# A query stage ordered by block, with the first unit's experts chosen in it

## Chip, cores and metric

The kernel runs on one core of one Trainium2 chip. The metric is the device time of one execution in microseconds (us). Differences are read against the kernel before. The engines are TensorE (PE, with its weight loads PEld), the vector engine (DVE), ScalarE (ACT), GpSimd (POOL) and SyncE (SP); SP and POOL issue the DMAs.

## What is computed

One layer of a decoder trunk for 512 prompt tokens and 8 sample tokens: two token mixers (an S5 branch and a Mamba-2 branch), an output projection, and a channel mixer that looks up experts by product keys. This case is about the last part. Per token and head (8 heads):

```
qv = (xb @ w_query).reshape(128, 8, 2, 128)
s  = einsum('thsd,hskd->thsk', qv, keys)          # two score rows of 128 per head
sv, si = top_k(s, 16)                             # 16 of each half
cand = sv[:, :, 0, :, None] + sv[:, :, 1, None, :]
fv, fi = top_k(cand.reshape(128, 8, 256), 16)     # 16 of the 256 sums: the experts
g   = softmax(fv)
act = gelu(einsum('thkd,td->thk', expert_down[eidx], xb)) * g
out = einsum('thk,thkd->td', act, expert_up[eidx])
```

xb is the normalised residual h2 of a block of 128 tokens; expert_down and expert_up have 16384 rows of 4 KB each.

## The kernel before

The program is a row of stages (`program`), each one block of hand-written instruction lists, one for each engine, that wait on semaphores; a stage begins when all engines have left the one ahead. The prompt is four blocks of 128 tokens. Blocks 0 and 1 go through the mixers in the stages ahead (`stage_front`, `stage_ssd`). Blocks 2 and 3 and the samples go through them inside the expert stage, as the stream `front()` that each engine advances a beat at a time between its expert work (`next(late, None)`).

`stage_query` does the output product of blocks 0 and 1 (`out`, 16 matmuls of 512 columns a block, line 1628), the residual and the normalisation of both blocks on DVE (lines 1694 to 1714, with a square and a root on ACT), three sample updates (`sample`, lines 1680 and 1685), the transposes of the tokens (line 1641) and of the sub-keys (line 1660), the queries of head 0 for both blocks (line 1650) and their scores (line 1502), which ACT stores (lines 1517 and 1518). SP stores the residual x1 of both blocks and h2 of block 1 to a scratch in memory. Line 1720 copies block 0's h2 to PSUM (`hb`), where the expert products read it.

`stage_peer` is the expert stage. Its work goes by unit: a unit is one head of one block (32 of them, and the samples). For each unit DVE chooses 16 experts for every token (`topk`, lines 2656 to 2705, 28 instructions; ACT does the Exp, line 2069), POOL gathers their rows of expert_down, 128 rows of 4 KB in one indirect DMA (`gather_down`, line 2031), DVE multiplies each gather with h2 (`products`, line 2715), ACT does the gelu (line 2074), POOL gathers the rows of expert_up (`gather_up`, line 2054) and PE adds them (`add`, line 2376). Gathers of expert_down go round a ring of ten buffers: the eleventh waits until the products of the first two have been read. At the start DVE's list reads `topk(0)`, `topk(1)`, `products(0)`. POOL's list begins with two memsets, a select and an iota (lines 2008 to 2012), which PE and DVE wait for.

On PE `front()` begins with head 1 of blocks 0 and 1 (the query products, line 2408, and its scores), then the input projection's pieces. Weights come in pieces of 1 MB through four slots; SP loads a piece (`load(p)`, line 1936) when the slot's last user is done. Piece 1, the first of the input projection, goes where head 0's query weights lay. ACT evacuates the input projection (line 2112) and begins the convolution (line 2115), DVE ends it (line 2762).

## Time and profile before

| | |
|---|---|
| median of 3 runs | 2028.26 us (2025.93 to 2031.54) |
| the profiled execution | 2033.01 us, of which the span of the trace is 2031.2 |
| busy, share of the span | PE 61%, DVE 68%, ACT 21%, POOL 52% |
| DMA | 696.11 MB, mean 343 GB/s |
| gathers (POOL's queue) | 149760 packets, 545.33 MB, 68.2% of 16 engines' span |
| loads and stores (SP's queue) | 109330 packets, 148.91 MB, 21.9% |

The busy shares are means over stages with different limits. The query stage runs from 438.4 to 484.3 us of the span, the expert stage from there to the end.

### The profile page before, as it was taken

What the parts mean: (1) busy time and instruction counts of PE and PEld (TensorE: products, weight loads), DVE (VectorE), ACT (ScalarE), POOL (GpSimd) and SP (SyncE); (2) the same over time, 40 slices, a digit from 0 to 9 for tenths busy, and PEclk for the clock granted to TensorE, in tenths of its full rate; (3) what the DMA queues carried; (4) which work ended last, traced back from release to release, by engine and by line L of the source; (5) the groups of instructions that cost most, each with busy time, mean ns of one, the idle gap of its engine ahead of it and who ended that gap; (6) DMA issues with size and microseconds to landing.
All of it is one profiled execution on the core that took longest, in us unless ns stands there. A gap on an engine that the chain in (4) does not pass through costs nothing.

```text
span 2031.2 us, 20955 instructions
## 1 busy us (share of the span) xinstructions
PE 1236.7 (61%) x6679; PEld 733.5 (36%) x6679; DVE 1377.2 (68%) x3357; ACT 432.3 (21%) x924; POOL 1059.3 (52%) x1104
## 2 busy tenths in 40 slices
PE   5999998598678777666376758822325323222344
PEld 3766666466556445444153325500001000000000
DVE  3999932666778655678866675667777776777631
ACT  4113443512333212233100112201101110110000
POOL 1022210001636655666655665667776777777773
PEclk9999999799788888787698869965666556566557
DMA  9366663556989999999999999999999999999996
GB/s 300 118 207 199 209 229 86 199 187 216 398 313 385 402 396 396 404 402 400 409 397 398 381 405 391 393 401 410 394 409 364 408 409 410 410 409 409 399 409 248
DMA packets 260312, 696.11 MB, mean 343 GB/s; under 512 B 23727, under 2 KB 109831, under 8 KB 259103
## 3 DMA queue, kind: packets, MB, share of 16 engines
q0 software_dynamic: 149760, 545.33, 68.2%
q1 hardware_dynamic: 109330, 148.91, 21.9%
q8 instruction: 54, 0.88, 0.2%
q10 hardware_dynamic: 1112, 0.53, 0.1%
q14 instruction: 56, 0.46, 0.1%
HBM read 685.74 MB, written 9.08 MB: 342 GB/s over the span
## 4 chain that ended last, share of the span: by engine, by line
DMA 29%; POOL 15%; PE 11%; DVE 10%; issue 9%; ACT 1%; DVEq 1%; POOLq 0%; ACTq 0%
DMA arena<-in_expert_up_dram,rows 21%; POOL arena L2054 8%; DMA arena<-in_expert_down_dram,expert 8%; POOL arena L2031 7%; PE ps L2376 6%; DVE arena L2715 5%; PE ps L2408 3%; PE ps L2384 1%; DVE arena L2762 1%; PE ps L2587 1%; DMA arena<-in_expert_up_dram,sample 1%; PE ps L1502 0%; DVEq L2656 0%; DVE arena L2663 0%; DVE arena L2662 0%
## 5 line engine op out<-in xcount | busy, mean ns | idle before, releaser
L2715 DVE CUSTOM_DVE_ANT_0 arena<-arena,ps 128x1024 f32<-128x1024 f32 x512 | 612.2, 1219 | 282.2 <-DMA arena<-in_expert_down_dram,expert 271.7
L2376 PE MATMUL ps<-arena 128*32 128x512 f32 x2048 | 369.6, 857 | 619.3 <-DMA arena<-in_expert_up_dram,rows 619.3
L2054 POOL DMA_INDIRECT arena<-in_expert_up_dram,rows x512 | 490.6, 958 | 304.5 <-issue 142.5
L2031 POOL DMA_INDIRECT arena<-in_expert_down_dram,expert x512 | 492.1, 961 | 209.8 <-issue 144.7
L2376 PEld LDWEIGHTS ps<-arena 128*32 128x32 f32 x2048 | 75.3, 137 | 844.7 <-issue 843.0
L2408 PE MATMUL ps<-arena 128*128 128x264 f32 (+1 forms) x1344 | 331.7, 407 | 32.1 <-ACT arena L2113 20.2
L2408 PEld LDWEIGHTS ps<-arena 128*128 128x128 f32 x1344 | 268.1, 203 | 104.0 <-issue 22.5
L736 PE MATMUL ps<-arena 128*128 128x256 f32 (+1 forms) x640 | 156.4, 401 | 0.8 <-ACT arena L541 0.8
L736 PEld LDWEIGHTS ps<-arena 128*128 128x128 f32 x640 | 123.4, 197 | 35.8 <-issue 13.6
L2074 ACT ACTIVATE arena<-arena 128x8 f32<-128x8 f32 x65 | 13.5, 208 | 576.7 <-DVE arena L2715 576.5
L470 POOL TENSOR_TENSOR arena<-arena 128x512 f32<-128x512 f32 x16 | 20.6, 1287 | 181.2 <-DVE arena L1111 181.2
L2008 POOL MEMSET arena<- 128x1024 f32 x1 | 1.0, 956 | 107.8 <-POOLq L2978 107.8
L2074 ACT ACT_TABLE_LOAD x43 | 55.2, 1283 | 0.8
L2587 PE MATMUL ps<-arena 128*128 128x256 f32 (+1 forms) x192 | 44.7, 390 | 0.0
L2084 ACT ACTIVATE arena<-ps 32x32 f32<-32x32 f32 x64 | 13.8, 216 | 144.9 <-PE ps L2356 138.1
L2715 DVE DVE_READ_ACCUMULATOR2_ANT arena<- 128x1 f32 x520 | 43.0, 83 | 0.0
L2069 ACT ACT_TABLE_LOAD x32 | 41.1, 1283 | 1.4 <-PEq L2978 0.9
L2069 ACT ACTIVATE arena<-arena 128x16 f32<-128x16 f32 x33 | 10.1, 307 | 146.2 <-DVE arena L2683 146.2
L2735 DVE TENSOR_TENSOR arena<-ps,arena 128x1024 f32<-128x1024 f32 (+1 forms) x4 | 4.9, 1219 | 53.6 <-PE ps L2376 53.1
L2663 DVE MAX8 arena<-arena 128x8 f32<-128x128 f32 (+1 forms) x99 | 33.6, 339 | 7.3
L2587 PEld LDWEIGHTS ps<-arena 128*128 128x128 f32 (+1 forms) x192 | 29.8, 159 | 17.8 <-issue 8.4
L1354 PE MATMUL ps<-arena 128*128 128x256 f32 x128 | 30.4, 403 | 7.5 <-DVE arena L1436 7.5
(472 smaller groups left out, 1764.8 us busy)
## 6 DMA issues: line engine op xcount, KB each, us to landing
arena<-in_w_in_dram SPq DMA_DIRECT2D x42, 1024.0 KB, 17.4
arena<-in_w_ada_dram SPq DMA_DIRECT2D x32, 512.0 KB, 5.9
arena<-in_w_query_dram SPq DMA_DIRECT2D x16, 1024.0 KB, 17.0
arena<-in_w_ada_dram SPq DMA_DIRECT2D x8, 1024.0 KB, 18.0
arena<-in_w_ada_final_dram SPq DMA_DIRECT2D x16, 512.0 KB, 4.9
arena<-in_expert_down_dram,expert POOLq DMA_INDIRECT x512, 12.5
arena<-in_expert_up_dram,rows POOLq DMA_INDIRECT x512, 12.3
out_dram<-arena SPq DMA_DIRECT2D x13, 512.0 KB, 3.3
```

What stands on the lines that cost most here:

```text
L470: G.tensor_tensor(sr, part[0], part[1], ALU.subtract).then_inc(s_sr, 1)
L736: last = mm(ps[:, 5 + n % 2, 0:wd], w, hA[:, k, 0:wd], start=(k == 0), stop=(k == KD - 1))
L1354: last = mm(ps[:, 4 + m % 4, 0:HA], brw[:, k, m * P:(m + 1) * P], cv[:, k, 0:HA], start=(k == 0), stop=(k == KD - 1))
L2031: G.indirect_dma_start(U[i], None, down, bass.IndirectOffsetOnAxis(ap=at, axis=0))\
L2054: G.indirect_dma_start(V_at(n, j), None, up, bass.IndirectOffsetOnAxis(ap=at, axis=0))\
L2069: SE.activation(w[par], fv, ACT.Exp, bias=ssum[:, 1:2], accum_out=ssum[:, 0:1]).then_inc(s_exp, 1)
L2074: SE.activation(gel[n % 2], dots[n % 2], ACT.Gelu).then_inc(s_gelu, 1)
L2376: last = mm(ps[32 * j:32 * j + 32, c, :], Z[:, j, m, :], V_at(n, 4 * half + j)[:, c * 512:(c + 1) * 512], start=(p % 4 == 0 and m == 0), s ...
L2408: last = mm(ps[:, bank[name, i, j], 0:n], weights(name, i)[:, k, j * P:(j + 1) * P], moving[:, k, 0:n], start=(k == 0), stop=(k == (3 if f ...
L2587: last = mm(ps[0:n, 2 + i, 0:256], mg[:, k, part], weights("wo", j)[:, k, :], start=(k == 0), stop=(k == KD - 1))
L2663: done(V.max(vals[:, 8:16], rep))
L2715: V.tensor_tensor_reduce(U[i], U[i], row, 1.0, 0.0, ALU.mult, ALU.add, dots[n % 2][:, j:j + 1]).then_inc(s_uused, 1)
```

## The change

It reorders the query stage by block and moves work across the border of the two stages.

- Unit 0's experts are chosen in the query stage. The instruction list of `topk` becomes a function `choose`, unchanged, which DVE calls there behind block 0's scores and ahead of block 1's normalisation; ACT does its Exp there. Its buffers become a class `Choice`. `stage_peer` no longer calls `topk(0)`; DVE raises the semaphores by hand instead.
- Sample 2's update, the scale's row and the copy of h2 to PSUM move ahead of that, behind block 0's normalisation.
- On PE block 1's output product is cut into pieces (k 0 to 2, 3, 4, 5 to 7) around block 0's transposes, queries and scores; the sub-keys are transposed ahead of the tokens.
- Block 1's head 0 (token transposes, queries, scores) moves to the head of PE's and ACT's lists in the expert stage; the store of block 1's h2 moves to the head of SP's list there, and the first piece of weights waits for these queries.
- POOL's constants move to the query stage. In the expert stage POOL waits for that store and for the transposes ahead of its first `gather_up`.

```diff
@@ stage_query, SP: order of the stores @@
             store(0)
             store(1)
-            sp.wait_ge(s_x1, 2)
-            sp.dma_start(keep_d[0:HA, :].rearrange("(b p) d -> p b d", p=P), x1).then_inc(s_kept, 16)
-            sp.wait_ge(s_h2, 2)
-            sp.dma_start(keep_d[HA:HA + P, :], h2[:, 1, :]).then_inc(s_kept, 16)
             store(2)
             sp.wait_ge(s_s9, 1)
             sp.dma_start(scale_d, scale9).then_inc(s_kept, 16)
-            sp.wait_ge(s_kept, 48)
+            sp.wait_ge(s_x1, 2)
+            sp.dma_start(keep_d[0:HA, :].rearrange("(b p) d -> p b d", p=P), x1).then_inc(s_kept, 16)
+            sp.wait_ge(s_kept, 32)
...
@@ stage_query, PE @@
-            tokens(0)
+            out(0, range(KD))
+            out(1, range(0, 3))
             pe.wait_ge(s_k, 16)
             for i in range(4):
...
+            pe.wait_ge(s_h2, 1)
+            for half in range(2):
+                pe.wait_ge(s_kT, 3 + half)
...
+            out(1, range(3, 4))
             pe.wait_ge(s_w[0], 16)
-            queries(0)
-            tokens(1)
-            queries(1)
-            pe.wait_ge(s_kT, 4)
-            pe.wait_ge(s_qT, 4)
-            Q.score(nc, ps, 0).then_inc(s_s, 1)
...
+            out(1, range(4, 5))
+            pe.wait_ge(s_qT, 2)
+            for t in range(2):
+                last = mm(ps[:, 4, t * P:(t + 1) * P], Q.qT[t][:, 0:P], kT[:, t, :], start=True, stop=True)
+            last.then_inc(s_s, 1)
+            out(1, range(5, KD))
@@ stage_query, DVE, in the loop over b @@
                 V.tensor_tensor(h2[:, b, :], h2[:, b, :], shift, ALU.add).then_inc(s_h2, 1)
-            sample(2)
-            dve.wait_ge(s_nine, 32)
...
+                if b == 0:
+                    sample(2)
+                    dve.wait_ge(s_nine, 32)
...
+                    V.tensor_copy(hb, h2[:, 0, :])
+                    dve.wait_ge(s_const, 1)
+                    V.tensor_copy(C.iota, integers["counting"])
+                    dve.drain()
+                    dve.wait_ge(s_srd, 1)
+                    choose(nc, dve, C, integers, [Q.scores(0, s) for s in range(2)], C.efb[0][:, 0, :], C.w[0],
+                           s_nmax, s_exp, 1)
+                    V.tensor_copy(integers["expert0"], C.efb[0][:, 0, :]).then_inc(s_top, 1)
@@ stage_peer, SP @@
+            sp.dma_start(keep_d[HA:HA + P, :], h2_one).then_inc(t_h2w, 16)
+            sp.wait_ge(t_oneq, 2)
             for p in range(1, 16):
                 load(p)
@@ stage_peer, POOL, gather_up(n) @@
+                if n == 0:
+                    pool.wait_ge(t_h2w, 16)
+                    pool.wait_ge(t_one, 2)
+                    pool.sem_inc(s_gatep, 1)
@@ stage_peer, PE, front() @@
+                for half in range(2):
+                    for k in range(4):
+                        kk = 4 * half + k
+                        last = nc.tensor.transpose(ps[:, 2 + half, k * P:(k + 1) * P], h2_one[:, kk * P:(kk + 1) * P], ident)
+                    last.then_inc(t_one, 1)
+                pe.wait_ge(t_onerd, 2)
+                for t in range(2):
+                    for k in range(KD):
+                        last = mm(ps[:, 2 + t, 0:P], Q.ring[0][:, k, t * P:(t + 1) * P], Q.h2T[:, k, P:HA],
+                                  start=(k == 0), stop=(k == KD - 1))
+                    last.then_inc(t_oneq, 1)
+                pe.wait_ge(t_oneqrd, 2)
+                for t in range(2):
+                    last = mm(ps[:, 4, t * P:(t + 1) * P], Q.qT[t][:, P:HA], Q.kT[:, t, :], start=True, stop=True)
+                last.then_inc(t_ones, 1)
                 for j in range(2):
                     product("q", 1, j, Q.h2T, HA)
@@ stage_peer, DVE @@
             late = front()
-            dve.wait_ge(s_const, 1)
-            done(V.tensor_copy(iota, iotai))
-            topk(0)
+            dve.sem_inc(s_top, 1)
+            dve.sem_inc(s_nmax, 1)
             topk(1)
```

How it moves the instructions shows in the built programs; the order counts a matmul once where the profile has two rows for it (of fp32 operands; a transpose is one in both). PE before, from the query stage's start (the first branch) to the expert stage's first products (behind the third; the second leaves the stage): output product, tokens of block 0 (L1641), keys (L1660), queries (L1650), tokens and queries of block 1, scores (L1502).

```order
L1620 UNCONDITIONAL_BRANCH
L1628 MATMUL ps<-arena 128x512 x32
L1641 MATMUL ps<-arena 128x128 x8
L1660 MATMUL ps<-arena 128x128 x16
L1650 MATMUL ps<-arena 128x128 x16
L1641 MATMUL ps<-arena 128x128 x8
L1650 MATMUL ps<-arena 128x128 x16
L1502 MATMUL ps<-arena 128x128 x4
L1547 UNCONDITIONAL_BRANCH
L2347 UNCONDITIONAL_BRANCH
L2408 MATMUL ps<-arena 128x256 x16
L1502 MATMUL ps<-arena 128x128 x4
```

PE of the change over the same stretch. L1714 is the output product, L1724 the keys, L1731 the tokens, L1739 the queries, L1745 the scores of block 0; L2502, L2507 and L2512 are block 1's transposes, queries and scores, and L2475 the products that were L2408.

```order
L1705 UNCONDITIONAL_BRANCH
L1714 MATMUL ps<-arena 128x512 x22
L1724 MATMUL ps<-arena 128x128 x16
L1731 MATMUL ps<-arena 128x128 x8
L1714 MATMUL ps<-arena 128x512 x2
L1739 MATMUL ps<-arena 128x128 x16
L1714 MATMUL ps<-arena 128x512 x2
L1745 MATMUL ps<-arena 128x128 x2
L1714 MATMUL ps<-arena 128x512 x6
L1633 UNCONDITIONAL_BRANCH
L2415 UNCONDITIONAL_BRANCH
L2502 MATMUL ps<-arena 128x128 x8
```

And behind that: queries and scores of block 1's head 0, then head 1's products and scores as before.

```order
L2507 MATMUL ps<-arena 128x128 x16
L2512 MATMUL ps<-arena 128x128 x2
L2475 MATMUL ps<-arena 128x256 x16
L1502 MATMUL ps<-arena 128x128 x4
L2475 MATMUL ps<-arena 128x256 x24
```

The output product now stands in four pieces, and 26 matmuls and transposes of block 1's head 0 that stood ahead of the border stand behind it, ahead of head 1's products.

POOL before, around the same border (the last branch enters the expert stage): the constants and the first gathers, L2031 of expert_down and L2054 of expert_up.

```order
L2978 ISA x2
L2004 UNCONDITIONAL_BRANCH
L2008 MEMSET arena 128x1024
L2009 MEMSET arena 8x128
L2010 AFFINE_SELECT arena<-arena 8x128
L2012 IOTA counting 128x16
L2031 DMA arena<-in_expert_down_dram,expert 128x1024 x16
L2054 DMA arena<-in_expert_up_dram,rows 128x1024 x8
```

POOL of the change, from the query stage's start: the constants, the branch that leaves the stage, the one that enters the next, and the gathers (L2087, L2114).

```order
L1664 UNCONDITIONAL_BRANCH
L1668 IOTA counting 128x16
L1669 MEMSET arena 128x1024
L1670 MEMSET arena 8x128
L1671 AFFINE_SELECT arena<-arena 8x128
L1633 UNCONDITIONAL_BRANCH
L3028 ISA
L2067 UNCONDITIONAL_BRANCH
L2087 DMA arena<-in_expert_down_dram,expert 128x1024 x16
L2114 DMA arena<-in_expert_up_dram,rows 128x1024 x8
```

The constants stand ahead of the border, and the sixteen gathers of expert_down are the first work behind it.

## Rows read from the trace of the kernel before

**Rows 1.** Stretches of the trace: us, busy of each engine, PEclk, DMA share, GB/s.

```profile
484.30:497.90 13.60, 11.06 (x47) 9.37 (x48) 9.64 (x41) 3.44 (x9) 1.69 (x4) 0.87 0.60 185
...
497.90:510.00 12.10, 9.38 (x51) 7.82 (x49) 10.40 (x38) 2.73 (x6) 9.27 (x10) 0.99 0.94 323
...
510.00:520.00 10.00, 2.11 (x5) 1.76 (x6) 8.79 (x19) 2.62 (x8) 7.08 (x8) 0.50 1.03 405
...
595.00:610.00 15.00, 13.64 (x78) 9.00 (x76) 13.34 (x44) 4.86 (x10) 6.13 (x7) 1.00 0.71 225
...
640.00:1530.00 890.00, 536.70 (x2949) 309.66 (x2948) 614.40 (x1510) 171.02 (x337) 579.20 (x602) 0.79 1.03 399
```

**Rows 2.** Order of time, query stage: start us, us, engine line op, idle before.

```profile
438.46 27.70 PE L1628 MATMUL ps<-arena 128*128 128x512 f32 x64 [2.30 <-PEq L2978]
...
452.55 1.23 DVE L1694 TENSOR_TENSOR arena<-ps,arena 128x1024 f32<-128x1024 f32 x1 [6.15 <-PE ps L1628]
...
458.26 1.22 DVE L1714 TENSOR_TENSOR arena<-arena 128x1024 f32<-128x1024 f32 x1
...
466.00 1.04 PE L1641 MATMUL ps<-arena 128*128 128x128 f32 x8
...
466.88 1.91 PE L1660 MATMUL ps<-arena 128*128 128x128 f32 x16
...
468.62 3.74 PE L1650 MATMUL ps<-arena 128*128 128x128 f32 x32
...
473.83 2.18 DVE L1680 SCALAR_TENSOR_TENSOR arena<-arena 128x128 f32<-128x128 f32 x8
...
478.89 1.21 DVE L1720 COPY ps<-arena 128x1024 f32<-128x1024 f32 x1
...
483.09 0.38 ACT L1518 ACTIVATE arena<-ps 128x256 f32<-128x256 f32 x1
```

**Rows 3.** Load of the sub-keys, by its tensor: issue and landing.

```profile
L1558 SPq DMA_DIRECT2D arena<-in_sub_keys_dram x1: 851/851/851, 442.4 to 442.4; - x1
...
DMA to landing us min/median/max: 16.1/16.1/16.1
```

**Rows 4.** The stretch in which the residual's store moves.

```profile
468.70:473.70 5.00, 3.66 (x33) 3.47 (x32) 2.62 (x4) 2.65 (x8) 0.00 (x0) 1.00 0.55 213
```

**Rows 5.** Order of time, the expert stage's first 27 us.

```profile
484.34 0.96 POOL L2008 MEMSET arena<- 128x1024 f32 x1 [107.77 <-POOLq L2978]
...
486.36 8.62 PE L2408 MATMUL ps<-arena 128*128 128x256 f32 x32 [3.59 <-POOL counting L2012]
...
486.60 0.30 DVE L2660 MAX8 arena<-arena 128x8 f32<-128x128 f32 x1
...
495.46 1.16 PE L1502 MATMUL ps<-arena 128*128 128x128 f32 x8 [0.47 <-ACT arena L2103]
...
496.84 0.17 DVE L2705 CAST expert<-arena 128x16 uint32<-128x16 f32 x1
...
497.34 0.29 DVE L2660 MAX8 arena<-arena 128x8 f32<-128x128 f32 x1 [0.33 <-ACT arena L1518]
...
497.99 1.16 POOL L2031 DMA_INDIRECT arena<-in_expert_down_dram,expert  x1 [11.68 <-DVE expert L2705]
...
511.22 0.93 POOL L2031 DMA_INDIRECT arena<-in_expert_down_dram,expert  x1 [0.89 <-DVE arena L2715]
```

**Rows 6.** The page's part 6: KB each, us to landing.

```profile
arena<-in_w_in_dram SPq DMA_DIRECT2D x42, 1024.0 KB, 17.4
```

**Rows 7.** Order of time: where two chains meet at a convolution.

```profile
541.06 1.22 DVE L2715 CUSTOM_DVE_ANT_0 arena<-arena,ps 128x1024 f32<-128x1024 f32 x1 [7.80 <-DMA arena<-in_expert_down_dram,expert]
...
546.71 0.60 ACT L2115 ACTIVATE arena<-arena 128x256 f32<-128x256 f32 x1
...
548.61 2.78 DVE L2762 SCALAR_TENSOR_TENSOR arena<-arena 128x256 f32<-128x256 f32 x6
...
595.53 2.80 DVE L2762 SCALAR_TENSOR_TENSOR arena<-arena 128x256 f32<-128x256 f32 x6 [9.52 <-ACT arena L2115]
```

More of the change, by code:

```diff
@@ L1518, in store, with __init__, take @@
         return nc.scalar.activation(self.mem(b + 2 * h * NK, 2 * NK), ps[:, 4, 2 * NK:4 * NK], ACT.Copy)
-def stage_query(nc, mem, sem, ps, A, O, mod_d, keep_d, scale_d):
+GATE = 8
+LAG = 4
+VR = 8
+class Choice:
+    def __init__(self, mem):
+        M = Map.Z
+        def take(*shape, rows=P):
+            nonlocal M
+            M += int(np.prod(shape))
+            return mem(M - int(np.prod(shape)), *shape, rows=rows)
+        self.Z = take(4, 8, 32)
+        self.sel = take(2 * PH, NS, rows=NS)
+        self.pick = take(NS)
+        self.s_rep = take(2, NK)
+        self.val, self.idxf = take(2, TOPK), take(2, TOPK)
+        self.cand, self.crep = take(TOPK, TOPK), take(TOPK, TOPK)
+        self.fij = take(2, TOPK)
+        self.oh = take(2 * TOPK, TOPK)
+        self.r01 = take(2, TOPK)
+        self.efb = [take(2, TOPK) for _ in range(2)]
+        self.actb = [take(2, TOPK) for _ in range(2)]
+        self.iota = take(TOPK)
+        self.fv = take(TOPK)
+        self.w = [take(TOPK) for _ in range(2)]
+        self.ssum = take(8)
+        self.dots = [take(GATE) for _ in range(2)]
+        self.gel = [take(GATE) for _ in range(2)]
+        self.acts = take(GATE)
+        self.sdiag = take(GATE, NS)
+        self.stat, self.rstd = take(1), take(1)
+        self.stat3, self.rstd3 = take(3), take(3)
+        self.tail = take(NCV, 11)
+        assert M <= Map.W, M
@@ L1544, in stage_query @@
     s_s, s_srd, s_s9, s_kept, s_dve = (sem("qy_" + n) for n in ("s", "srd", "s9", "kept", "dve"))
-    hparts = [(b, half) for b in range(2) for half in range(2)]
+    s_pc, s_const, s_nmax, s_exp, s_top = (sem("qy_" + n) for n in ("pc", "const", "nmax", "exp", "top"))
     with nc.Block() as block:
@@ L1622, in _, with out @@
             mm = nc.tensor.matmul
-            for b in range(2):
-                for k in range(KD):
+            def out(b, ks):
+                for k in ks:
                     if b == 0 and k in (4, 6):
```

215 lines of the change are left out of this document (99 added, 116 removed).

## Prediction

> **What bounds the kernel now.** I read the stretches of the trace first, since one mean over the span hides that the stages have different limits. In the long part of the expert stage the DMA engines are full: from 640 to 1530 us their share is 1.03 at 399 GB/s, with the vector engine at 614 of 890 us [rows 1]. There the kernel is as fast as its gathers, and only two things move its end: when that flow gets going, and how often it runs dry. So the start of the stage matters. From 484.3 to 497.9 us the engines moved 185 GB/s, from 497.9 to 510.0 323, and from 510 on about 405 [rows 1]. It also runs dry once more, from 595 to 610 us, at a share of 0.71 [rows 1].
>
> The order of time shows what sets this start. The query stage ends with ScalarE's last copy of scores (483.09 for 0.38 us) [rows 2]; 0.87 us later the expert stage begins (484.34) [rows 5]. The vector engine chooses for unit 0 from 486.60 to 497.01, and the first gather is issued at 497.99 [rows 5]. Unit 1 is chosen from 497.34, right behind TensorE's products and scores for head 1 (486.36 and 495.46) [rows 5]. Only then come unit 0's products: a vector engine's program is in order. Ten gathers fit the ring; the eleventh (511.22) waited for a product, not for a choice [rows 5].
>
> **The change, part by part.** Times are on the axis of the trace of before.
>
> *Query stage.* TensorE does block 0's output product as before (vector starts on it at 452.55) [rows 2]. One 512-column row of the profile costs 27.70/64 = 0.43 us [rows 2]; each matmul of the order is two such rows. The next six take 5.2 us, to 457.7. The keys land at 442.4 + 16.1 = 458.5 [rows 3], so there is a wait of 0.8 us; their transposes take 1.91 us [rows 2], to 460.4. ScalarE's copies of them end near 461.2 (its copies last about as long as the transposes, and begin 0.6 us behind; an estimate). Tokens take 1.04 [rows 2], the second half behind the last copy, to 461.8; two matmuls 1.7, behind which their copy hides: 463.5. Queries 3.74 [rows 2]: 467.2. Two more matmuls 1.7, two scores (half of head 1's 1.16 [rows 5]) and a copy of 0.38: scores stand at 470.1. On the vector engine block 0's rows end at 458.26 + 1.22 = 459.5 [rows 2]; behind them sample 2 and the scale take 478.89 - 473.83 = 5.1 us and the copy to PSUM 1.2 [rows 2], to 465.8. All of that lies in the wait for the scores; without this cover it would cost 6.3 us.
>
> From 470.1 the vector engine is the path. Choosing takes 497.0 - 486.6 = 10.4 us [rows 5], to 480.5; ScalarE's load of a table for Exp fits, since its result is wanted only after the index work, and the load back for the square root falls beside the square (worth 1.3 us, an estimate, if it doesn't). Block 1's output product was finished at about 475, so its normalisation runs at the chain's own pace: 459.5 - 452.5 = 6.9 us [rows 2], to 487.4. The residual stands 2.5 us into it, at 483.0; its store of 1 MB moves in the 5 us of [rows 4] and now ends the stage on the SP queue: 488.0. With 0.87 us between stages the expert stage begins at 488.9, **4.6 us later**.
>
> *First gathers.* GpSimd's constants (2.0 us, 484.34 to 486.36 [rows 5]) and unit 0's choice are gone from the head of the stage. The first gather comes about 0.8 us into it (before, 0.98 us lie between the choice's end and the gather), 489.7 instead of 497.99: **8.3 us earlier**. Ten go out by 502 ((511.22 - 0.89 - 497.99)/10 = 1.23 us apart); the eleventh still waits for unit 0's second product.
>
> *The choice of unit 1.* That product stands behind the choice of unit 1 on the vector engine, and so behind TensorE, which now begins with block 1's head 0. Transposes and copies 2.4 us, queries 4.4, copies and scores 0.9: 496.5. The first two terms are bounded by 1.8 and 3.74 (2.4 GHz throughout, the rates of the query stage) and 2.8 and 7.5 (1.2 GHz throughout, TensorE's part doubled). I take a part at the lower level, nearer the first bound, since TensorE has been idle for 14 us and before restarts in the same way: over 484.3 to 497.9 us the granted clock was 0.87 [rows 1], and head 1's products (486.36) took 8.62 us against 32 times 0.22, half of the 0.43 above, so 7.0 [rows 2, 5]. By 496.5 TensorE is warm, so these 7.0 us end at 503.5. The score is 0.5 us behind and the choice 497.34 - 495.46 = 1.9 us behind that [rows 5]: it begins at 505.9 instead of 497.34, **8.6 us later**. It has unit 0's choice ahead of it no more, but that was over before the scores came anyway (0.33 us of idle time in that row), so taking it away shortens nothing here.
>
> *What this carries.* Unit 0's products, the eleventh gather (511.22 + 8.6 = 519.8), ScalarE's gelu and the convolution's inputs behind it are all late by 8.6 us; the ten early gathers lie landed. Two chains meet at 548.61, at a convolution on the vector engine: the gathers of unit 1, for which it sat idle 7.80 us (541.06), and ScalarE's input of that convolution, ready at 546.71 + 0.60 = 547.3 [rows 7]. The first has room for most of 8.6 us; the second has 1.3. So 8.6 - 1.3 = **7.3 us** pass. Up to 595 the same loop (products, gelu, input, convolution) is what the vector engine waits for (9.52 us at 595.53 [rows 7]) and the DMA runs dry behind it [rows 1]; from there the full flow carries the delay to the end.
>
> *Off the path.* The new store of block 1's rows in the expert stage (0.5 MB, 1.3 us at 400 GB/s) replaces one in the query stage. GpSimd's wait for it and for two transposes is met 20 us before it is reached. The load of the input weights' first piece waits for head 0's queries: 495.8 instead of 484.34; see the third rival. Behind that wait on the SP queue stand all later pieces, and for them TensorE's projections.
>
> **Sum.** 4.6 (stage) + 7.6 (TensorE from the stage's start to head 1's products, 496.5 - 488.9) - 2.0 (the constants' wait) - 1.6 (8.62 against 7.0) = 8.6; less 1.3 of slack, 7.3 us. The profiled execution took 2033.01 us (span 2031.2 and 1.8 around it), so 2040.3 on its scale. It lies 4.7 above the median of the runs shown, 2028.26; on that scale the forecast is 2035.5.
>
> **Rivals.**
>
> *The early gathers carry their 8.3 us to the end: 2020.0.* For it: the flow is full later on, and ten gathers are 5.2 MB, 13 us of it. Against it: the ring holds ten rows and the eleventh waits for the choice of unit 1. It decides if that choice begins no later than before, at 497.3; by my sum TensorE is then in head 1's products. The Trainium skill, "DMA: Bandwidth & Descriptors", section "Rules for kernel authors", advises just this: issue the DMA early, compute, and wait for it late. No run here yet shows what that is worth in this stage. 0.13.
>
> *Only bytes count: 2032.1.* Here the ScalarE chain catches up and the gathers alone decide. Up to 520 before had moved 13.6 x 185 + 12.1 x 323 + 10 x 405 = 10.5 MB [rows 1], by 521.2 some 11.0. After has ten gathers (5.24 MB) and four pieces of weights (4.19): 9.4 MB, then an empty queue until the eleventh gather. 1.5 MB at 400 GB/s are 3.8 us. For it: the 7.80 us of idle time. Against it: the slack of 1.3 us at the same place. It decides if that slack is over 5 us. 0.20.
>
> *The choice is held up further: 2039.* ScalarE copies the first input product ahead of unit 1's Exp, and that product needs the late piece of weights. Such a piece takes 17.4 us in the median, mostly beside gathers [rows 6], and 5 to 6 when alone (an estimate, by the 5 us of [rows 4]). Issued at 495.8 it lands between 501 and 513; up to about 509 it costs nothing, at 513 it costs 4 us. A longer stretch at TensorE's lower clock adds up to 2. Middle: 3.5 more. 0.17.
>
> *Late by 5 to 10 us, as summed:* 0.50. About a third of it lies under 6.1 us.
>
> **How the numbers follow.** 0.3% is 6.1 us, about what a measurement of this kernel tells from no change. Slower by more: two thirds of 0.50, and 0.17: 0.50. Within: the rest of it and 0.20: 0.37. Faster: 0.13. The range leaves out the first rival and the far end of the third: 2027 to 2041. The likeliest case's own is 2033 to 2038.
>
> **What would show it.** The expert stage begins near 489, its first gather near 490, ten gathers stand on GpSimd and then a gap of 15 us or more; unit 1's choice begins near 506; the convolution at 548.6 moves to about 556, waiting for ScalarE. I am wrong if the eleventh gather is issued before 512, or if the vector engine waits at that convolution for a gather and not for ScalarE.

## The result

The changed kernel takes 2035.84 us (median of 7 runs, 2034.54 to 2037.69), the kernel before 2028.18 (7 runs, 2024.65 to 2031.54): a ratio of 1.0039, 95% interval 1.0027 to 1.005. It is slower by 7.7 us. The forecast was 7.3. The sum behind it is right only in part, as the sections below show: by the end of unit 1's choice the delay was 4 us larger than forecast, and some of it was given back later, which was not forecast.

The profiled execution of the change took 2035.51 us (span 2033.7). Its trace can't be laid straight over that of before, since all of it stands earlier: the output product of the query stage begins at 432.09 us, before at 438.46 [rows 2], though the stages ahead are the same code. So times of the change are read from 432.09 on; adding 6.37 puts them on the axis of before. From that point to the end the change takes 1601.63 us, before 1592.75: 8.9 us more.

The stretches of the change, the first five at the same distance from the query stage as those of [rows 1], the last one its first 200 us. The columns are those of [rows 1]: us, busy time of PE, PEld, DVE, ACT and POOL, granted clock, DMA share, GB/s.

```profile
477.93:491.53 13.60, 7.77 (x41) 7.21 (x41) 2.62 (x3) 2.98 (x6) 6.02 (x7) 0.57 0.64 227
491.53:503.63 12.10, 8.72 (x44) 7.39 (x44) 1.78 (x10) 2.14 (x7) 3.60 (x4) 0.98 1.01 373
503.63:513.63 10.00, 8.89 (x29) 7.42 (x30) 6.73 (x25) 2.50 (x5) 0.00 (x0) 0.68 0.68 214
588.63:603.63 15.00, 14.49 (x63) 12.31 (x64) 4.68 (x10) 3.97 (x14) 4.89 (x6) 0.78 0.90 341
633.63:1523.63 890.00, 543.06 (x2981) 316.69 (x2981) 615.22 (x1495) 173.19 (x343) 577.94 (x600) 0.79 1.03 399
...
432.09:632.09 200.00, 149.63 (x638) 112.11 (x639) 136.17 (x383) 59.04 (x130) 69.29 (x74) 0.86 0.84 301
```

The same 200 us in the kernel before:

```profile
438.46:638.46 200.00, 157.12 (x672) 118.26 (x676) 146.81 (x401) 59.42 (x136) 74.60 (x80) 0.86 0.90 325
```

The flow starts earlier (227 GB/s against 185, then 373 against 323 [rows 1]), as the ten early gathers do, and then breaks off: 214 GB/s where before had 405. The long full stretch is the same, 399 GB/s. After 200 us the change has moved 24 GB/s x 200 us = 4.8 MB less, 12 us of full flow at 400 GB/s.

The query stage of the change in order of time; it answers to [rows 2]:

```profile
432.09 19.12 PE L1714 MATMUL ps<-arena 128*128 128x512 f32 x44 [2.30 <-PEq L3028]
...
446.18 1.22 DVE L1773 TENSOR_TENSOR arena<-ps,arena 128x1024 f32<-128x1024 f32 x1 [6.08 <-PE ps L1714]
...
452.29 1.97 PE L1724 MATMUL ps<-arena 128*128 128x128 f32 x16 [1.07 <-DMA arena<-in_sub_keys_dram]
...
463.25 0.38 ACT L1700 ACTIVATE arena<-ps 128x256 f32<-128x256 f32 x1 [1.89 <-PE ps L1745]
463.67 0.29 DVE L1574 MAX8 arena<-arena 128x8 f32<-128x128 f32 x1 [2.19 <-ACT arena L1700]
...
474.00 1.22 DVE L1773 TENSOR_TENSOR arena<-ps,arena 128x1024 f32<-128x1024 f32 x1
...
476.50 0.37 SPq L1660 DMA_DIRECT2D keep_scratch<-arena  x1
...
479.20 1.28 DVE L1789 SCALAR_TENSOR_TENSOR arena<-arena 128x1024 f32<-128x1024 f32 x1 [1.16 <-ACT arena L1685]
```

This went as forecast: the keys are waited for (1.07 us), unit 0's choice runs from 463.67 (470.0 on the axis of before; forecast 470.1) to 474.00, and block 1's normalisation stands behind it. The vector engine waits 1.16 us for ScalarE's square root, ahead of which ScalarE loads a table for 1.28 us; the forecast had named this as open.

The expert stage, up to the two convolutions, ahead of it two stretches for the granted clock; it answers to [rows 5, 7]:

```profile
482.70:488.00 5.30, 4.61 (x20) 4.21 (x21) 0.00 (x0) 1.19 (x2) 3.41 (x4) 0.50 0.68 228
488.00:494.00 6.00, 5.63 (x36) 5.21 (x34) 0.00 (x0) 1.27 (x5) 4.48 (x6) 0.88 0.89 300
...
482.70 1.94 PE L2502 MATMUL ps<-arena 128*128 128x128 f32 x8 [14.34 <-PEq L3028]
483.68 1.16 POOL L2087 DMA_INDIRECT arena<-in_expert_down_dram,expert  x1 [49.66 <-DVEq L2946]
...
485.33 5.81 PE L2507 MATMUL ps<-arena 128*128 128x128 f32 x32 [0.69 <-ACT arena L2208]
...
491.17 1.31 SPq L1996 DMA_DIRECT2D arena<-in_w_in_dram  x2
...
492.05 7.07 PE L2475 MATMUL ps<-arena 128*128 128x256 f32 x32
...
495.11 0.94 POOL L2087 DMA_INDIRECT arena<-in_expert_down_dram,expert  x1 [0.30 <-issue]
...
501.55 0.29 DVE L1574 MAX8 arena<-arena 128x8 f32<-128x128 f32 x1 [19.81 <-ACT arena L1518]
...
504.74 13.20 PE L2475 MATMUL ps<-arena 128*128 128x256 f32 x48 [3.92 <-DMA arena<-in_w_in_dram]
...
513.89 0.16 DVE L1602 RECIPROCAL arena<-arena 128x1 f32<-128x1 f32 x1 [2.19 <-ACT arena L2129]
...
517.52 0.94 POOL L2087 DMA_INDIRECT arena<-in_expert_down_dram,expert  x1 [21.48 <-DVE arena L2766]
...
544.67 1.22 DVE L2766 CUSTOM_DVE_ANT_0 arena<-arena,ps 128x1024 f32<-128x1024 f32 x1 [5.10 <-DMA arena<-in_expert_down_dram,expert]
...
553.98 2.80 DVE L2813 SCALAR_TENSOR_TENSOR arena<-arena 128x256 f32<-128x256 f32 x6 [1.70 <-ACT arena L2175]
...
601.79 2.80 DVE L2813 SCALAR_TENSOR_TENSOR arena<-arena 128x256 f32<-128x256 f32 x6 [10.24 <-ACT arena L2175]
```

GpSimd issues ten gathers from 483.68 to 495.11 and then stands 21.48 us. The vector engine stands 19.81 us for head 1's scores, chooses from 501.55, and waits 2.19 us more for unit 1's Exp. ScalarE does that Exp behind its copy of the first input product, and this product came late for want of its weights (3.92).

### The profile page after: what moved, and what is told of

The parts are those of the page before. It is cut to its first block, busy times and chain, and to the rows that moved or that the text cites. A ratio compares the mean times of both kernels' runs of the same rounds, so it can differ in the third digit from the quotient of the medians.

```text
span 2033.7 us, 20962 instructions
## 1 busy us (share of the span) xinstructions
PE 1225.0 (60%) x6679; PEld 729.7 (36%) x6679; DVE 1376.7 (68%) x3357; ACT 435.7 (21%) x926; POOL 1063.8 (52%) x1104
## 4 chain that ended last, share of the span: by engine, by line
DMA 26%; POOL 18%; PE 11%; issue 11%; DVE 9%; DVEq 1%; ACT 1%; POOLq 0%; SPq 0%; ACTq 0%
DMA arena<-in_expert_up_dram,rows 16%; POOL arena L2114 9%; POOL arena L2087 9%; DMA arena<-in_expert_down_dram,expert 7%; PE ps L2443 5%; DVE arena L2766 4%; PE ps L2475 3%; DMA arena<-in_w_in_dram 2%; PE ps L2670 1%; DMA arena<-mod_scratch 1%; DVE arena L2813 1%; PE ps L2451 1%; DMA arena<-in_expert_up_dram,sample 1%; DVEq L1570 0%; PE ps L1502 0%
## 5 line engine op out<-in xcount | busy, mean ns | idle before, releaser
L2443 PE MATMUL ps<-arena 128*32 128x512 f32 x2048 | 361.7, 840 | 620.2 <-DMA arena<-in_expert_up_dram,rows 620.2
L2114 POOL DMA_INDIRECT arena<-in_expert_up_dram,rows x512 | 493.4, 964 | 297.8 <-issue 147.9
L2087 POOL DMA_INDIRECT arena<-in_expert_down_dram,expert x512 | 493.7, 964 | 267.6 <-issue 142.2
L2475 PE MATMUL ps<-arena 128*128 128x264 f32 (+1 forms) x1344 | 331.5, 407 | 33.7 <-ACT arena L2173 17.3
L2475 PEld LDWEIGHTS ps<-arena 128*128 128x128 f32 x1344 | 267.6, 203 | 104.9 <-issue 21.4
L736 PE MATMUL ps<-arena 128*128 128x256 f32 (+1 forms) x640 | 151.3, 391 | 0.8 <-ACT arena L541 0.8
L736 PEld LDWEIGHTS ps<-arena 128*128 128x128 f32 x640 | 119.7, 191 | 34.4 <-issue 13.6
L1574 DVE MAX8 arena<-arena 128x8 f32<-128x128 f32 (+1 forms) x99 | 32.6, 329 | 24.8 <-ACT arena L1518 19.8
L2670 PE MATMUL ps<-arena 128*128 128x256 f32 (+1 forms) x192 | 44.3, 387 | 0.0
L1577 DVE MAX8 arena<-arena 128x8 f32<-128x128 f32 (+1 forms) x99 | 33.6, 339 | 7.7 <-issue 0.4
```

What stands on the lines that cost most here:

```text
L736: last = mm(ps[:, 5 + n % 2, 0:wd], w, hA[:, k, 0:wd], start=(k == 0), stop=(k == KD - 1))
L1574: done(V.max(vals[:, 0:8], src))
L1577: done(V.max(vals[:, 8:16], rep))
L2087: G.indirect_dma_start(U[i], None, down, bass.IndirectOffsetOnAxis(ap=at, axis=0))\
L2114: G.indirect_dma_start(V_at(n, j), None, up, bass.IndirectOffsetOnAxis(ap=at, axis=0))\
L2443: last = mm(ps[32 * j:32 * j + 32, c, :], Z[:, j, m, :], V_at(n, 4 * half + j)[:, c * 512:(c + 1) * 512], start=(p % 4 == 0 and m == 0), s ...
```

## The experiments

My theory: the end follows the choice of unit 1 and the emptying of the ring behind it, and the early gathers are worth nothing. Rivals: the gathers carry their lead; the late weights are a cause of their own; choosing in the query stage itself costs. Twelve runs followed: the change once more, the kernel before once more (a single execution, for its profile), and ten variants. Each median is read against that of the kernel before on the same chip (2026.56 to 2027.27; 2028.18 for the first row).

The table gives medians and ratios, and from each profile how far, counted from the start of the query stage, the first, the eleventh and the 61st gather and the end lie behind the kernel before (mean of its two profiles: 59.5, 73.5, 170.8 and 1592.8 us; a minus is earlier). Gathers of expert_down and expert_up are counted together. The two profiles of the kernel before differ by 1.5 us at the eleventh gather and by 0.1 at the end, those of the change by 1.3 at the end. The ratios are not the quotients of the medians (for TensorE kept busy that quotient is 1.0061).

| kernel | median us | ratio (95%) | 1st | 11th | 61st | end |
|---|---|---|---|---|---|---|
| the change | 2035.84 | 1.0039 (1.0027 to 1.005) | -7.9 | +11.9 | +12.9 | +8.8 |
| the change again | 2036.74 | 1.0053 (1.0033 to 1.0073) | -7.9 | +11.9 | +12.9 | +10.2 |
| products first | 2033.82 | 1.0038 (1.0026 to 1.005) | -7.9 | -9.3 | +9.6 | +7.0 |
| gathers held | 2038.80 | 1.0055 (1.0034 to 1.0077) | +11.1 | +10.1 | +10.9 | +10.1 |
| Exp first | 2037.07 | 1.0053 (1.0034 to 1.0071) | -7.9 | +10.0 | +10.1 | +9.8 |
| TensorE kept busy | 2038.83 | 1.0049 (1.0036 to 1.0062) | -8.0 | +12.6 | +13.2 | +10.3 |
| head 1 first | 2033.19 | 1.0031 (1.002 to 1.0042) | -7.9 | +5.2 | +6.3 | +3.5 |
| head 1 and products first | 2039.83 | 1.0055 (1.0039 to 1.007) | -8.0 | -9.4 | +13.3 | +13.4 |
| both blocks, then the choice | 2028.04 | 1.0009 (0.9999 to 1.002) | -10.4 | +1.0 | 0.0 | 0.0 |
| the same, head 1 in the query stage | 2026.56 | 0.9996 (0.9985 to 1.0006) | -6.0 | -6.4 | -0.5 | -4.3 |
| before, choice delayed | 2037.52 | 1.0047 (1.0034 to 1.006) | -0.1 | +12.4 | +12.9 | +10.0 |
| before, weights delayed | 2029.32 | 1.0014 (1.0002 to 1.0027) | 0.0 | +0.1 | +4.3 | +3.5 |

**The change and the kernel before, once more.**

> The changed kernel once more, unaltered, to have it on the chip of the next three and a second profile of it. Its profiled execution reached the query stage 6.4 us earlier than that of the kernel before, in code that both share, and this part of the difference should not come again: if it is variation between executions, the query stage begins anywhere from 432 to 439 us here, and from its start to the end the kernel takes 1601.6 +- 2 us, 8.9 more than before (1592.75). Ratio 1.003 to 1.005. Rival: the change itself makes the earlier stages shorter (another placement of buffers or code); then the query stage begins at 432 +- 1 again.

> The kernel before, unaltered, for a second profile of it. In the first the query stage began at 438.46 us of the span, in the profiles of the change and of its variants, whose earlier stages are the same code, at 429.3 to 436.1. If this is variation between executions, it begins between 429 and 437 here, and the end is 1592.75 +- 2 us behind that; if the change shortened the earlier stages, at 438 +- 1 again.

The query stage began at 430.15 us in the second profile of the change and at 429.88 in that of before (an execution of 2024.47 us, span 2022.7). So the early difference varies between executions and isn't the change's. Behind it the kernel before took 1592.80 us, 0.05 from its first profile, the change 1602.96, 1.3 from its first. Read this way the change costs 8.8 to 10.2 us, and the medians (7.7 and 10.0 apart) agree.

**Unit 0's products ahead of unit 1's choice.** In the vector engine's list:

```diff
+            products(0)
             topk(1)
...
-                products(n)
+                if u:
+                    products(n)
```

> The changed kernel with unit 0's products ahead of unit 1's choice in the vector engine's list, so that the ring of ten is emptied while TensorE is still in head 1's products. My theory: the early gathers are worth nothing in the change because the ring stands full from 495 to 517 us behind that choice; now the eleventh gather goes out near 502 instead of 517.5, the gap on GpSimd shrinks from 21 us to 7 or less, and the 12.7 us by which the eleventh gather was late become a lead of some 3 us. The convolution still waits for ScalarE, whose chain (gelu, input, convolution) begins earlier for unit 0 and later for unit 1: 3 to 8 us faster than the changed kernel, 2028 to 2033, ratio 1.000 to 1.003. Rival 1 (the choice of unit 1 alone sets the end, since it paces ScalarE): the choice is now up to 10 us later still, as 16 products of 1.2 us stand ahead of it, and the time is 2038 to 2044. Rival 2 (bytes decide): the DMA engines get 16 more gathers of 1.24 us in before 521 us, about 6 of which had no place before: 8 us faster, 2028 or less.

The eleventh gather went out 21 us earlier than in the change, but the end only 2 to 3 us. What was gained in the ring was lost at the Exp:

```profile
508.10 12.26 PE L2475 MATMUL ps<-arena 128*128 128x256 f32 x43 [7.10 <-DMA arena<-in_w_in_dram]
...
517.40 0.17 DVE L1602 RECIPROCAL arena<-arena 128x1 f32<-128x1 f32 x1 [5.52 <-ACT arena L2129]
```

TensorE now waited 7.10 us for the weights, and the choice 5.52 for its Exp. The weights were issued 59 us into the query stage, as in the change, but six more gathers were issued beside them; that these slowed the weights is likely and was not tested. Neither rival's time came. The ring was empty 21 us sooner and hardly any of it reached the end, so the eleventh gather alone doesn't tell the time. Of my 3 to 8 us there were 2.9 by the medians on this chip and 1.8 to 3.2 by the profiles, and the ratio missed my 1.003.

**The early gathers taken away.** On GpSimd, ahead of the first gather:

```diff
+            pool.wait_ge(t_srd, 1)
             for n in range(NSTEP):
                 gather_down(n)
```

> The changed kernel with its early gathers taken away: GpSimd issues none until the scores of head 1 have been stored, about 501 us instead of 483.7. My theory (they are worth nothing where they stand): the ten gathers go out from 501 to 513, still ahead of the eleventh at 517.5, so the time stays, 2034 to 2037, within 1 us of the changed kernel; with the weight pieces alone on the DMA engines in between it may even come 2 us down, since the first of them lands sooner and frees the Exp. Rival (the early gathers carry what they are early, and without them the change would have lost more): 6 to 17 us slower than the changed kernel, 2042 or more.

The first gather came 19 us later than in the change and the end stands at +10.1, between the change's two (+8.8, +10.2). The median, 2038.80, is above the range that I gave, with an interval that overlaps the change's; the rival's 6 to 17 us are not there. The early gathers are worth nothing that these runs can tell where they stand.

**The Exp ahead of the input product.** `softmax(2, 1)` moves in ScalarE's list from behind `raw(0, 0)` to behind `store(1)`.

> The changed kernel with unit 1's Exp ahead of the first input product's evacuation in ScalarE's list, so that the choice of unit 1 no longer waits for the first piece of weights. There the vector engine stood 2.2 us for the Exp (513.89), and ScalarE 9.55 us for TensorE (511.07) ahead of it. My theory: the choice ends 2 us earlier, the eleventh gather goes out at 515.5, and the kernel is 1.5 to 2.5 us faster than the changed one, 2033 to 2034.5. Rival (the delay at the choice doesn't reach the end; what passes is set at the convolution by the input product itself, which no order of the Exp brings forward): within 0.5 us of the changed kernel, 2035.5 to 2036.5, as the choice ends earlier and the convolution waits longer.

The choice came 1.9 us earlier, as the theory says, and so did the 61st gather (+10.1 against +12.9); the end (+9.8) and the median didn't move. By the end the rival is right, though not by its mechanism: the convolution came earlier too (599.92 us against 596.99 at the second one, with the query stage at 430.15 and 430.09), and the gain was lost between the 61st gather and the end, where this kernel gives back 0.3 us and the change 2.7 to 4.1.

**TensorE kept busy.** 14 matmuls whose product nothing reads, at the end of TensorE's query stage:

```diff
             out(1, range(5, KD))
+            for _ in range(14):
+                mm(ps[:, 5, :], mg[:, 0, 0:P], wo[0][:, 0, 0:512], start=True, stop=True)
```

> The changed kernel with 14 matmuls of 512 columns added at the end of TensorE's query stage; their product is not read by anything. They fill TensorE's idle time from about 465 to 477 us, of the 14.3 us in which it waits for block 1's h2, so that the clock is at the upper level when block 1's head 0 begins. In the change these transposes took 1.94 us and these queries 5.81, against 1.04 and 1.87 (half of 3.74) at the upper level in the kernel before. My theory: TensorE is part of the path here, choice of unit 1 and the first piece of weights come 3 to 5 us earlier, and 3 to 4 us of it reach the end: 2032 to 2034.5, ratio to before 1.002 to 1.004 where the change has 1.005. Rival (the clock falls again in the 5 us left, or the added work itself is in the way): queries take 4 us or more again and the time is that of the change, 2035.5 to 2037.

The rival's mechanism is right, though the median is 1.8 us above its range. The stretches of this kernel, the added work in the first:

```profile
470.00:482.00 12.00, 12.00 (x29) 5.13 (x27) 8.74 (x24) 3.04 (x6) 0.00 (x0) 1.00 0.22 87
484.53:488.00 3.47, 2.78 (x13) 2.38 (x14) 0.00 (x0) 1.19 (x2) 2.10 (x2) 0.54 0.59 181
488.00:494.00 6.00, 5.63 (x34) 5.44 (x34) 0.00 (x0) 0.55 (x2) 4.57 (x5) 0.69 0.87 298
...
486.88 6.10 PE L2509 MATMUL ps<-arena 128*128 128x128 f32 x32 [0.69 <-ACT arena L2210]
```

TensorE was busy without a gap from 470 to 482.2, at a granted clock of 1.00. 2.3 us of idle time followed at the border, and behind them it was 0.54 and 0.69 (in the change 0.50 and 0.88): the queries took 6.10 us, no less than in the change (5.81).

**Head 1 ahead of block 1's head 0**, with the Exp first; and the same with unit 0's products first.

```diff
                 pe.wait_ge(t_onerd, 2)
+                for j in range(2):
+                    product("q", 1, j, Q.h2T, HA)
+                yield from until(1)
+                score(1)
                 for t in range(2):
                     for k in range(KD):
...
-                for j in range(2):
-                    product("q", 1, j, Q.h2T, HA)
-                yield from until(1)
-                score(1)
```

> The changed kernel with head 1's products and scores ahead of block 1's head 0 queries and scores on TensorE and ScalarE, and unit 1's Exp ahead of the first input product. Unit 1's choice then waits for block 1's transposes only, not for its queries: it begins 5 to 7 us earlier than in the change, near 495 us of its axis, 4 after the kernel before. The first piece of weights, which waits for these queries, is issued up to 6 us later than in the change, and the input product with it. My theory (two chains meet at the convolutions; the choice is one, the input product the other): the gathers of unit 1 come 6 us earlier, but the convolution still waits for ScalarE, so the end moves by 0 to 3 us only: 2033.5 to 2036.5. Rival (the choice alone sets the end): 5 to 7 us faster than the change, 2029.5 to 2031.5.

> As the run with head 1 first, and with unit 0's products ahead of unit 1's choice. The products alone were worth 1.6 to 3 us against the change. If what they gain is the emptied ring, it adds up with the earlier scores only where the choice of unit 1 waits for the products no longer than for the scores: the products run from about 491 to 512 us, so the earlier scores (495) find the vector engine busy. My theory: the time is that of the products alone, 2033 to 2035. Rival (the two add): 2030 or less.

Head 1 first: eleventh gather 6.7 us earlier than in the change, end 5.3 to 6.7 earlier (+3.5). By the profile the rival that the choice alone sets the end is nearer; the median (2033.19, 2.7 to 3.6 lower) lies between my range and the rival's, nearer mine. With the products first as well the time was not that of the products alone, as I had said, and the two did not add: by median and by profile it was the slowest of all. The weights, issued at 503.71 behind thirteen gathers, held up the input product:

```profile
514.35 0.16 DVE L1602 RECIPROCAL arena<-arena 128x1 f32<-128x1 f32 x1
...
516.44 12.80 PE L2474 MATMUL ps<-arena 128*128 128x256 f32 x48 [11.68 <-DMA arena<-in_w_in_dram]
```

This run goes against my theory as I put it. Counted from the query stage (436.05), the last step of unit 1's choice that waits for the Exp (the RECIPROCAL) came at 78.3 us, 3.5 us earlier than in the change (81.8), and the eleventh gather 21 us earlier; the input product came at 80.4 us against 72.7, and the end was later (+13.4). So late weights can set the end by themselves. What the end follows in all runs is the 61st gather, from which it differs by some 4 us at most, and not the choice alone.

**One half of the change alone.** Unit 0 is chosen in the query stage, but behind both normalisations; block 1's head 0 stays in the query stage.

```diff
@@ query stage, DVE @@
                 if b == 0:
                     sample(2)
...
-                    choose(nc, dve, C, integers, [Q.scores(0, s) for s in range(2)], C.efb[0][:, 0, :], C.w[0],
-                           s_nmax, s_exp, 1)
+            choose(nc, dve, C, integers, [Q.scores(0, s) for s in range(2)], C.efb[0][:, 0, :], C.w[0],
+                   s_nmax, s_exp, 1)
@@ query stage, PE @@
+            queries(0)
+            tokens(1)
+            queries(1)
```

> The changed kernel with only one of its two halves kept: unit 0's experts are chosen in the query stage, but behind both blocks' normalisations, and block 1's transposes, head 0 queries and scores stay in the query stage, beside that choice (TensorE there as in the kernel before, scores of block 0 ahead of block 1's). The vector engine does sample 2 and the scale between the blocks. By my theory the loss of the change is that block 1's head 0 stands between the border and head 1's products, behind a choice that holds up its normalisation. Here the normalisation ends 6.9 us behind the output product, as before (473.0 on the axis of before), the choice ends near 485, the expert stage begins at 485.5 +- 1.5 (before 484.3), its gathers 12 us earlier than before, and head 1's products at once, without the wait for GpSimd's constants: unit 1's choice begins at 496 +- 2 (before 497.3). So within 3 us of the kernel before, 2024 to 2030, ratio 0.999 to 1.001, 7 to 12 us faster than the change. Rival (choosing in the query stage is itself what costs, by its Exp's tables, its place on the vector engine or the early gathers' use of the DMA engines): 2034 or more.

The forecast of the theory is met, the rival falls: choosing in the query stage costs nothing by itself. The expert stage's first gather came 10.4 us earlier than in the kernel before, and neither the time (ratio 1.0009) nor the end (0.0) moved:

```profile
479.22 10.14 PE L2481 MATMUL ps<-arena 128*128 128x256 f32 x32 [5.80 <-PEq L3018]
...
480.19 1.16 POOL L2106 DMA_INDIRECT arena<-in_expert_down_dram,expert  x1 [47.16 <-DVEq L2936]
...
491.72 0.29 DVE L1574 MAX8 arena<-arena 128x8 f32<-128x128 f32 x1 [13.47 <-ACT arena L1518]
...
505.58 0.94 POOL L2106 DMA_INDIRECT arena<-in_expert_down_dram,expert  x1 [13.05 <-DVE arena L2756]
```

Head 1's products took 10.14 us here (7.07 in the change, behind other work), so the choice began at 491.72, 60.6 us into the query stage; before at 497.34 [rows 5], 58.9 into it; that is 3 us behind my figure for it. The eleventh gather again waits, 13.05 us, for a product.

**Head 1 in the query stage too**, built on this one:

```diff
@@ query stage, PE @@
             queries(1)
             pe.wait_ge(s_w[1], 16)
+            for t in range(2):
+                Q.project(nc, ps, 2 + t, HA).then_inc(s_q, 1)
+            pe.wait_ge(s_qT, 6)
+            pe.wait_ge(s_srd, 2)
+            Q.score(nc, ps, 1).then_inc(s_s, 1)
```

> As the run with both blocks first, and with head 1's products, scores and their copies moved into the query stage too, where TensorE stood idle from 473.4 us beside the choice of unit 0; unit 1's Exp stands ahead of the first input product. In the seven kernels run so far the end followed the lag of unit 1's choice (and of the eleventh gather behind it), and not the first gather: a first gather 10.4 us earlier with the choice 1.7 us later than before gave 0.0 us. By that theory this kernel is faster: the expert stage begins at 483 +- 1.5 us of that run's axis (4 later, as products and scores take 7.0 + 1.9 us behind 473.4), its gathers 6 us earlier than before, but unit 1's choice begins with the stage, 8 us earlier than in that run and 6 to 7 earlier than before. The eleventh gather goes out 6 to 8 us earlier than before, the end comes 4 to 7 us earlier: 2020 to 2024, ratio 0.9965 to 0.998. Rival (the convolutions' input, set by the first piece of weights, is what the end follows): that piece is issued 4 us later than in that run, about as before, and the time stays within 2 us of before, 2025 to 2029.

In the profile the end is 4.3 us earlier, as the theory says; the median is in the rival's range, 0.7 us below that of before at a ratio of 0.9996 (0.9985 to 1.0006), which is no gain that the runs can tell. Against the change it is faster: the intervals lie apart. Where its lead went shows in these rows:

```profile
488.54 0.29 DVE L1574 MAX8 arena<-arena 128x8 f32<-128x128 f32 x1 [5.99 <-ACTq L2235]
...
493.17 8.80 PE L2489 MATMUL ps<-arena 128*128 128x256 f32 x32 [6.92 <-DMA arena<-in_w_in_dram]
...
502.51 0.94 POOL L2116 DMA_INDIRECT arena<-in_expert_down_dram,expert  x1 [0.96 <-DVE arena L2762]
...
510.27 0.21 ACT L2159 ACTIVATE arena<-arena 128x8 f32<-128x8 f32 x1 [9.33 <-DVE arena L2762]
...
510.87 13.63 PE L2489 MATMUL ps<-arena 128*128 128x256 f32 x48 [3.61 <-ACT arena L2198]
```

The gap on GpSimd is gone (0.96 us). The eleventh gather is 6.4 us early, the 61st only 0.5: ScalarE waits 9.33 us for unit 0's products to take their gelu, and TensorE's next input product waits for ScalarE. The lead of the gathers meets a second chain that is hardly earlier, the one that the rival names: the second convolution stands 156.4 us behind the start of the query stage, before at 157.1 and 156.6. Which of the two readings of the end is right, the runs leave open.

**The two delays, each by itself, in the kernel before.**

```diff
             topk(0)
+            for _ in range(18):
+                done(tt(oh, oh, oh, ALU.min))
             topk(1)
```

> The kernel before, with only one of the two delays of the change put into it: 18 vector operations of 512 columns (0.69 us each, 12.4 us in all, their result is overwritten unread) stand ahead of unit 1's choice. Gathers of unit 0, TensorE and the weights stay where they were. In the two profiles of the kernel before, the end stood 1592.75 and 1592.80 us behind the start of the query stage; in those of the change 1601.63 and 1602.96, with the eleventh gather 12.7 us late. My theory: the choice of unit 1 alone explains this. The eleventh gather is 12.4 us late here, the DMA engines have moved some 4 to 5 MB less by 200 us from the start of the query stage, and the end comes 8 to 10.5 us later: ratio 1.004 to 1.0055, 2034.5 to 2038. Rival (the first weights, 13 us late in the change and not here, are a cause of their own): 0 to 5 us later only, ratio 1.0025 or less.

```profile
502.08 0.29 DVE L2660 MAX8 arena<-arena 128x8 f32<-128x128 f32 x1
...
515.56 0.94 POOL L2031 DMA_INDIRECT arena<-in_expert_down_dram,expert  x1 [12.26 <-DVE arena L2715]
...
522.23 13.46 PE L2408 MATMUL ps<-arena 128*128 128x256 f32 x48 [9.36 <-ACT arena L2113]
...
429.62:629.62 200.00, 149.74 (x637) 112.18 (x638) 148.39 (x401) 55.90 (x128) 70.87 (x74) 0.85 0.84 300
```

With nothing changed but the choice and what stands behind it on the vector engine (13.6 us later than in [rows 5], as the added work took a little longer than put), the kernel shows the change's eleventh gather (+12.4), its 61st (+12.9), its 300 GB/s over the first 200 us and its end (+10.0; ratio 1.0047). The theory's numbers are met and the rival falls: a late choice is enough for the whole loss.

```diff
+            sp.wait_ge(t_mm, 2)
             for p in range(1, 16):
                 load(p)
```

> The kernel before, with only the other delay of the change: the first pieces of weights wait for head 1's products, so they are issued near 495.0 us instead of 484.3 (13 us later in the change). My theory: they cost what they hold up in the choice and no more. Unit 1's Exp stands behind the first input product, so the choice waits for these weights 2 to 4 us beyond its own end, the eleventh gather is 2 to 5 us late, and the end comes 1 to 4 us later: ratio 1.0005 to 1.002. Rival (the input products themselves are the path to the convolutions): the whole 10.7 us less the 1.3 of slack pass, 8 to 10 us later, ratio 1.004 to 1.005.

```profile
491.21 1.00 SPq L1936 DMA_DIRECT2D arena<-in_w_in_dram  x2
...
504.72 0.16 DVE L2699 RECIPROCAL arena<-arena 128x1 f32<-128x1 f32 x1 [1.00 <-ACT arena L2070]
...
543.35 1.22 DVE L2716 CUSTOM_DVE_ANT_0 arena<-arena,ps 128x1024 f32<-128x1024 f32 x1 [11.40 <-DMA arena<-in_expert_down_dram,expert]
```

The size is the theory's (+3.5 us, ratio 1.0014), the mechanism only in part: the choice waited 1.00 us, not 2 to 4, the eleventh gather was not late (+0.1) and the 61st was (+4.3). So late weights do cost something of their own, behind the choice, less than half of the rival's 8 to 10 us. The two delays don't add up in the change: the delay of the choice alone already gives all that it lost.

## Why the prediction was right, and where it was not

On the axis of before, with 6.37 us added:

- **Expert stage 4.6 us later, at 488.9.** TensorE began there at 482.70, 489.1. Right. **First gather at 489.7:** 490.05. Right; ten gathers and a gap of 15 us or more: ten, and 21.48.
- **Unit 1's choice at 505.9, 8.6 us later.** 501.55, 507.9: 10.6 later. The term that was mis-sized is TensorE from the stage's start to head 1's products: 7.6 us forecast (its three parts add up to 7.7), 492.05 - 482.70 = 9.35 measured, since the queries took 5.81 us where 4.4 was put. The granted clock was at its lower level, 1.2 GHz, from 482.70 to 488.00 (0.50), and 0.88 over the 6 us behind; the forecast had put most of the queries at the upper one. The products' 7.0 us (7.07) were right.
- **The eleventh gather at 519.8.** 517.52, 523.9: 4.1 late. Half is TensorE's slow start, the other half the wait for the Exp (2.19 us). This is the third rival, the choice held up by late weights, which I had kept apart with a chance of 0.17: it came true at the choice.
- **At the convolution near 556, waiting for ScalarE, 7.3 us carried.** It waited for ScalarE (1.70 us), at 553.98, 560.35: 11.7 us later. Read against that row, the slack of 1.3 us was there, and the 4.4 us too few are, but for 0.3, those of the choice. It belongs to that one execution, though: in the second profile of the kernel before the same convolution waited for ScalarE, so the 1.3 is no firm term.

```profile
539.38 2.79 DVE L2762 SCALAR_TENSOR_TENSOR arena<-arena 128x256 f32<-128x256 f32 x6 [0.56 <-ACT arena L2115]
```

- **From there the full flow carries the delay to the end.** This step failed. Of 11.7 us 8.8 to 10.2 reach the end; in the table the end is up to 4 us less late than the 61st gather. What gives it back isn't settled: the full stretch moves 399 GB/s in both kernels. One place shows: from the 850th to the 900th gather the lag falls from 11.0 to 8.4 us in the first profile of the change and from 11.7 to 9.1 in the second. There GpSimd waits for TensorE's sums (line 2376) two or three times in the kernel before, 1.10 to 1.68 us each, and once in the change (0.89, 0.99); that these waits are the cause was not tested, and the runs with products first and with Exp first lose nothing at this place. In the first profile 1.5 us more came back elsewhere, in the second almost nothing.
- **The sum** came out near in part by luck: the 4.4 us missing at the convolution and the 1.5 to 2.9 us given back later cancel in part: 8.8 to 10.2 us by the profiles, 7.7 and 10.0 by the medians, 7.3 forecast. That the scale had to go from before's one execution to the medians (2040.3 to 2035.5) was right: that execution reached the query stage 8.6 us after the second profile.
- **The rivals.** That the early gathers carry their lead is refuted twice: taken away, the end stayed (+10.1 against +8.8 and +10.2); made 10.4 us early with the choice within 2 us of its place, they gained nothing (0.0). The Trainium skill, "DMA: Bandwidth & Descriptors", section "Rules for kernel authors", advises to issue a DMA early and to wait for it late. This case agrees only where the consumer is ready too: gathers 6.0 us early with a choice that was early as well brought the end 4.3 us forward in the profile, while the medians show no gain that the runs can tell (0.7 us). That only bytes count missed: 1.5 MB were put down by 521 us, but the queue ran empty behind that point, and at 200 us 4.8 MB were missing, 12 us of full flow where 8.8 to 10.2 were lost. Nor was its condition met, a slack of over 5 us at the convolution.

## What to carry to other kernels

When work is moved ahead to start a stream of transfers sooner, follow the ring to the instruction that empties it. If that one stands behind a choice, a clock or a list on another engine that the same move makes later, the stream stops when the ring is full. Emptying the ring sooner is not enough either: done 21 us sooner it gave back 2 to 3 us here, as the next unit's choice and its weights were still late. Test such a sum by putting its one delay into the old kernel: 13.6 us of idle work there gave the whole loss, which no undoing in the new one did.

## What the runs showed of the hardware

- Identical code ahead of the query stage ended between 429.3 and 438.5 us of the span, over fourteen profiles, while the remainder repeated to 0.05 us in the two profiles of the kernel before and to 1.3 in those of the change. A difference of a few us is read from a common point of the program.
- TensorE's granted clock was 0.54 over the 3.5 us behind 2.3 us of idle time that followed 12 us of unbroken work. In the change it was 0.50 over the 5.3 us behind 14.34 us without work. Filling the time ahead of the border didn't help here.
- Two 1 MB pieces of weights issued just ahead of the first gathers let TensorE start 5.3 us later (487.86 to 493.17); issued among the ten gathers of the change it was 13.6 (491.17 to 504.74), behind thirteen, with three more to come, 12.7 (503.71 to 516.44), and among sixteen, in the run with products first, 16.8 (491.35 to 508.10). Issued 4.8 us behind the last of ten gathers, with head 1 first, it was 6.0 (497.01 to 503.02). Early gathers are not free for those who load beside them.
